# A mixture-of-experts decoder step: the last expert pair by column eighths, and its final norm with the root taken on token partitions

### What is the reference?

```python
def rmsnorm(x, g):
    xf = x.astype(jnp.float32)
    r = xf * lax.rsqrt(jnp.mean(xf * xf, axis=-1, keepdims=True) + EPS)
    return (r * g.astype(jnp.float32)).astype(x.dtype)
...
    def expert_block(args):
        xb, e = args
        g = jnp.minimum(xb @ lp['w_gate'][e] + lp['b_gate'][e], SWIGLU_LIMIT)
        u = jnp.clip(xb @ lp['w_up'][e] + lp['b_up'][e], -SWIGLU_LIMIT, SWIGLU_LIMIT)
        act = g * jax.nn.sigmoid(SWIGLU_ALPHA * g) * (u + 1.0)
        return act @ lp['w_down'][e] + lp['b_down'][e]
...
    h = rmsnorm(x, lp['g_ffn']) * (1.0 + sc_f) + sh_f
    x = x + gt_f * moe(h, lp)
...
    y_prompt = rmsnorm(yp, g_final)
    y_sample = rmsnorm(ys, g_final)
```

### What does the change do?

The down weights of every expert are laid out by eighths of the columns where they were by quarters. In the last pair the last two down units come in pieces of a half, a quarter and a quarter, and the product is taken in columns of two, two, two, one and one eighths. The combine of chunks 0 to 3 moves ahead of the last two units and uses three banks in turn. VectorE adds the result chunk by chunk, ScalarE squares each chunk and also multiplies it by the final gain. The sums of squares are taken with the squares as the stationary operand, so that they lie on token partitions (128 x 3); root and reciprocal act on those, and three matmuls with an identity spread the result to all partitions. VectorE multiplies two chunks at a time, GpSimd no longer takes part, and `yT` is stored with the partition as the outer axis.

```diff
-POOL_Y = 3
+EIGHTH = D // 8
+COMB = (0, 1, 7)
+SSB, RSTDB = 4, 3
...
-            def load_split(k, e, slots):
+            def load_split(k, e, slots, last):
                 w = [exp_source(k + s, e) for s in range(2)]
-                for part in range(2):
-                    c = slice(part * LOAD // 2, (part + 1) * LOAD // 2)
+                cuts = (0, LOAD // 2, 3 * LOAD // 4, LOAD) if last else (0, LOAD // 2, LOAD)
+                for part in range(len(cuts) - 1):
+                    c = slice(cuts[part], cuts[part + 1])
                     for s in range(2):
-                        done = exp_landed[slots[s]] if part == 0 else split_landed(k + s)
+                        done = (exp_landed[slots[s]], split_landed(k + s), lead_landed)[part]
                         sp.dma_start(ring[:, slots[s], c], w[s][:, c]).then_inc(done, 16)
...
-                        load_split(k, lambda s: es[s], [exp_slot(j, k + s) for s in range(2)])
+                        load_split(k, lambda s: es[s], [exp_slot(j, k + s) for s in range(2)], (q, k) == (LAST, PER - 2))
...
-            for first, last in ((POOL_Y, 5), (5, 7), (7, KC)):
-                store_y(first, last, last - POOL_Y)
+            for q in range(0, KC, 2):
+                store_y(q, q + 2, q // 2 + 1)
...
-            def down_part(p, slots, widths, ks, quarter=None, bank=None):
+            def down_part(p, slots, widths, ks, quarter=None):
                 wa, tiles = tiles_of(widths)
-                r = slice(0, 2) if quarter is None else slice(quarter, quarter + 1)
-                w = [ring[:, slots[2 * p + s], :].rearrange("p (r k n) -> p r k n", r=2, k=KC) for s in range(2)]
+                r = slice(0, 4) if quarter is None else slice(2 * quarter, 2 * quarter + 2)
+                w = [ring[:, slots[2 * p + s], :].rearrange("p (r k n) -> p r k n", r=4, k=KC) for s in range(2)]
                 for k in ks:
                     for c, s in tiles:
-                        if bank is None:
-                            o = ps[c, 4 + p, :].rearrange("p (r n) -> p r n", r=2)[:, r]
-                        else:
-                            o = ps[c, bank, 0:D // 4].rearrange("p (r n) -> p r n", r=1)
+                        o = ps[c, 4 + p, :].rearrange("p (r n) -> p r n", r=4)[:, r]
                         last = mm(o, A[:, k, c], w[s][:, r, k, :], False, k == KC - 1)
...
-            def last_down_bias():
-                mm(ps[:, 4, :], moe["pick"][0:NE, :], b_down[0:NE, :], True, False)
-                for quarter, bank in ((0, 5), (1, 6)):
-                    c = slice(quarter * D // 4, (quarter + 1) * D // 4)
-                    mm(ps[:, bank, 0:D // 4], moe["pick"][NE:2 * NE, :], b_down[NE:2 * NE, c], True, False)
+            def last_bias(first, n, bank):
+                half, at = first // 4, first % 4 * EIGHTH
+                rows = slice(NE * half, NE * (half + 1))
+                mm(ps[:, bank, 0:n * EIGHTH], moe["pick"][rows, :], b_down[rows, at:at + n * EIGHTH], True, False)
+            def last_columns(slots, first, n, bank, ks=range(KC)):
+                for k in ks:
+                    for s in range(2):
+                        c = slice(s * CAP, (s + 1) * CAP)
+                        w = ring[:, slots[first // 4 * 2 + s], :].rearrange("p (r k n) -> p r k n", r=4, k=KC)
+                        last = mm(ps[c, bank, 0:n * EIGHTH].rearrange("p (r n) -> p r n", r=n), A[:, k, c],
+                                  w[:, first % 4:first % 4 + n, k, :], False, k == KC - 1)
+                        if k == KC - 1 and (first + n) % 4 == 0:
+                            last.then_inc(exp_used, 1)
+                if (first + n) % 4:
+                    last.then_inc(down_half, 1)
...
-                last_down_bias()
+                for first, n, bank in ((0, 2, 4), (4, 2, 5), (6, 1, 6)):
+                    last_bias(first, n, bank)
                 product(1, 2, X, loads[third:2 * third], slots[third:2 * third], (2, 3), half_done=half_mm, q=q)
-                loads, slots, w = loads[2 * third:], slots[2 * third:], (CAP, CAP)
+                loads, slots = loads[2 * third:], slots[2 * third:]
...
                 def combine_last(ms):
                     for m in ms:
-                        mm(ps[:, m, 0:T], moe["y"][:, m * P:(m + 1) * P], moe["selT"]).then_inc(comb_mm, 1)
+                        if m >= len(COMB):
+                            pe.wait_ge(x2_ready, m - len(COMB) + 1)
+                        mm(ps[:, COMB[m % len(COMB)], 0:T], moe["y"][:, m * P:(m + 1) * P], moe["selT"]).then_inc(comb_mm, 1)
                 turn_half(0)
                 pe.wait_ge(actT_half, 1)
                 down_landed(0, loads, slots)
-                down_part(0, slots, w, range(0, KC // 2), 0)
+                last_columns(slots, 0, 2, 4, range(0, KC // 2))
                 turn_half(1)
                 turn_sel(q)
                 pe.wait_ge(actT_ready, q + 1)
-                down_part(0, slots, w, range(KC // 2, KC), 0)
+                last_bias(2, 2, 3)
+                last_bias(7, 1, 2)
+                last_columns(slots, 0, 2, 4, range(KC // 2, KC))
                 down_rest_landed(0, q)
-                down_part(0, slots, w, range(KC), 1)
+                last_columns(slots, 2, 2, 3)
+                pe.wait_ge(selT_ready, q + 1)
+                pe.wait_ge(half_copied, 3)
+                combine_last((0, 1, 2, 3))
                 down_landed(1, loads, slots)
-                down_part(1, slots, w, range(KC), 0, 5).then_inc(down_half, 1)
-                pe.wait_ge(selT_ready, q + 1)
-                pe.wait_ge(half_copied, 2)
-                combine_last((0, 1, 2, 3))
+                last_columns(slots, 4, 2, 5)
                 down_rest_landed(1, q)
-                down_part(1, slots, w, range(KC), 1, 6)
-                pe.wait_ge(half_copied, 3)
+                last_columns(slots, 6, 1, 6)
+                pe.wait_ge(half_copied, 4)
                 combine_last((4, 5))
+                pe.wait_ge(lead_landed, LAST_PIECES)
+                last_columns(slots, 7, 1, 2)
+                final_sums(0, (0, 1))
+                pe.wait_ge(half_copied, 5)
+                combine_last((6,))
+                final_sums(0, (2, 3))
                 pe.wait_ge(y_ready, q + 1)
-                combine_last((6, 7))
-            def final_sums(r):
-                pe.wait_ge(sq_sums, r + 1)
-                mm(ps[:, 0, 0:T], cn("ones"), y_sq[:, 0, :], True, False)
-                for m in range(4, KC):
-                    pe.wait_ge(f_sq, 4 * r + m // 2 + 1)
-                    last = mm(ps[:, 0, 0:T], cn("ones"), y_sq[:, m, :], False, m == KC - 1)
-                last.then_inc(meansq, 1)
+                combine_last((7,))
+            def final_sums(r, ms):
+                for m in ms:
+                    pe.wait_ge(f_sq, KC * r + m + 1)
+                    for t, (t0, n) in enumerate(TILES):
+                        for c in range(0, P, n):
+                            last = mm(ps[c:c + n, SSB, t:t + 1], y_sq[:, m, t0:t0 + n], cn("ones", P, 1),
+                                      (m, t) == (0, 0), m == KC - 1)
+                if m == KC - 1:
+                    last.then_inc(meansq, 1)
+            def spread_root(r):
+                pe.wait_ge(rstd_ready, r + 1)
+                for t, (t0, n) in enumerate(TILES):
+                    last = mm(ps[:, RSTDB, t0:t0 + n], rtok[0:n, t:t + 1].to_broadcast([n, P]), cn("ident", n, n))
+                last.then_inc(rstd_wide, 1)
...
-            final_sums(0)
+            final_sums(0, range(4, KC))
+            spread_root(0)
...
                 A(rstd[:, 0:1], eps, ACT.Sqrt)
+                def copy_columns(first, n, bank, done):
+                    A(moe["y"][:, first * EIGHTH:(first + n) * EIGHTH], ps[:, bank, 0:n * EIGHTH], ACT.Copy).then_inc(done, 1)
+                act.wait_ge(down_half, 2)
+                copy_columns(0, 2, 4, half_copied)
                 act.wait_ge(exp_used, q * PER + PER - 2)
-                A(moe["y"][:, 0:AW], ps[:, 4, :], ACT.Copy).then_inc(half_copied, 1)
-                act.wait_ge(down_half, 1)
-                A(moe["y"][:, AW:AW + 256], ps[:, 5, 0:256], ACT.Copy).then_inc(half_copied, 1)
-                squares_of(0)
-                squares_of(2)
+                copy_columns(2, 2, 3, half_copied)
+                for m in range(3):
+                    square(0, m)
+                    scale(m)
+                act.wait_ge(down_half, 3)
+                copy_columns(4, 2, 5, half_copied)
+                square(0, 3)
+                act.wait_ge(down_half, 4)
+                copy_columns(6, 1, 6, half_copied)
+                scale(3)
                 act.wait_ge(exp_used, q * PER + PER)
-                A(moe["y"][:, AW + 256:D], ps[:, 6, 0:256], ACT.Copy).then_inc(y_ready, 1)
-            def squares_of(q):
-                for m in range(q, q + 2):
-                    act.wait_ge(x2_ready, m + 1)
```

(127 more changed lines are left out.)

### What does the profiler show before the change?

How to read it: one execution, slowest core, us unless ns; L and a number is a source line. 1 busy time by engine, 2 the same in 40 slices (tenths; PEclk the granted TensorE clock), 3 DMA queues, 4 the chain that set the end, 5 groups by cost and what they waited for, 6 DMA issues and landing times.

```text
span 1176.5 us, 15771 instructions
## 1 busy us (share of the span) xinstructions
PE 1113.9 (95%) x6581; PEld 519.4 (44%) x6582; DVE 296.2 (25%) x687; ACT 154.1 (13%) x265; POOL 42.3 (4%) x53
## 2 busy tenths in 40 slices
PE   6999999999999999898989899999898999999995
PEld 2656546734444343434343434343434343434543
DVE  3345432512121221211212121212121212122234
ACT  1442233211010010100000010110100100001012
POOL 0040304000000000000000000000000000000001
PEclk9999999999999999999999999999999999999998
DMA  9583677789999999999999999999999999999992
GB/s 378 238 315 126 256 289 296 310 314 392 428 427 428 426 427 426 427 427 427 427 428 427 427 428 430 428 428 428 429 428 429 428 428 428 428 427 421 428 419 89
DMA packets 39080, 452.69 MB, mean 385 GB/s; under 512 B 4209, under 2 KB 6641, under 8 KB 7665
## 3 DMA queue, kind: packets, MB, share of 16 engines
q1 hardware_dynamic: 37872, 448.81, 90.9%
q0 software_dynamic: 752, 2.60, 0.6%
q10 hardware_dynamic: 400, 0.49, 0.1%
HBM read 447.98 MB, written 3.91 MB: 384 GB/s over the span
## 4 chain that ended last, share of the span: by engine, by line
PE 70%; DMA 26%; ACT 2%; DVE 1%; issue 1%; SPq 0%; DVEq 0%
PE ps L644 69%; DMA arena<-in_w_exp 23%; DMA arena<-in_w_front 3%; ACT arena L1477 1%; DMA arena<-in_xT 1%; PE ps L1136 1%; SPq L523 0%; DVE arena L1571 0%; PE ps L916 0%; DVE arena L2004 0%; DVE arena L2007 0%; PE ps L683 0%; DVE arena L1916 0%; PE ps L918 0%; ACT arena L1500 0%
## 5 line engine op out<-in xcount | busy, mean ns | idle before, releaser
L644 PE MATMUL ps<-arena 128*64 128x512 f32 (+10 forms) x6304 | 1079.4, 516 | 49.2 <-DMA arena<-in_w_exp 31.6
L644 PEld LDWEIGHTS ps<-arena 128*64 128x64 f32 (+4 forms) x6304 | 488.8, 146 | 629.8 <-issue 559.1
L1477 ACT ACTIVATE arena<-ps 128x1024 f32<-128x1024 f32 x45 | 45.9, 1024 | 514.2 <-PE ps L644 514.2
L1936 DVE TENSOR_SCALAR arena<-ps 128x1024 f32<-128x1024 f32 x15 | 18.4, 1223 | 264.3 <-PE ps L644 264.3
L1571 DVE TENSOR_TENSOR arena<-arena 128x1024 f32<-128x1024 f32 (+12 forms) x96 | 65.1, 698 | 51.2 <-ACT arena L1485 16.8
L1571 DVE TENSOR_TENSOR arena<-arena,ps 128x320 f32<-128x320 f32 (+2 forms) x128 | 59.0, 466 | 74.7 <-PE ps L644 69.4
L1944 DVE TENSOR_SCALAR arena<-ps 128x1024 f32<-128x1024 f32 x15 | 18.4, 1225 | 193.2 <-PE ps L644 193.2
L1485 ACT ACTIVATE arena<-arena 128x1024 f32<-128x1024 f32 x16 | 16.9, 1057 | 248.6 <-DVE arena L1936 228.8
L2212 POOL TENSOR_SCALAR arena<-arena 128x320 f32<-128x320 f32 x3 | 3.2, 1078 | 952.2 <-DVE arena L1571 952.2
L1929 DVE COPY arena<-arena 128x64 f32 (+3 forms) x32 | 5.0, 193 | 124.3 <-PE ps L644 124.3
L1922 DVE TENSOR_SCALAR arena<-arena 128x64 f32<-128x64 f32 (+3 forms) x96 | 22.9, 306 | 0.0
(11 more groups left out here) (157 smaller groups left out, 191.8 us busy)
## 6 DMA issues: line engine op xcount, KB each, us to landing
arena<-in_w_exp SPq DMA_DIRECT2D x178, 2048.0 KB, 23.5
arena<-in_w_front SPq DMA_DIRECT2D x38, 1024.0 KB, 10.0
arena<-in_w_exp SPq DMA_DIRECT2D x28, 1024.0 KB, 23.1
arena<-in_s0T SPq DMA_DIRECT2D x1, 2048.0 KB, 13.8
out_ssmsT<-arena POOLq DMA_DIRECT2D x4, 512.0 KB, 7.1
arena<-in_xT SPq DMA_DIRECT2D x1, 1280.0 KB, 6.5
arena<-in_vec SPq DMA_DIRECT2D x1, 898.0 KB, 18.6
out_yT<-arena SPq DMA_DIRECT2D x2, 320.0 KB, 3.7
```

The lines of the kernel that those rows point to most:

```text
L644: return pe.matmul(o, l, r, start=start, stop=stop, skip_group_check=True)
L1477: A(moe[name].rearrange("p (a b) -> p a b", a=2), ps[:, bank:bank + 2, :], ACT.Copy).then_inc(done, 1)
L1936: V.tensor_scalar(halves("g"), blocks(0), LIMIT, None, ALU.min).then_inc(g_ready, 1)
```

### How fast was the old version?

| | before |
|---|---|
| time, median of 3 runs | 1178.01 us (1177.96 to 1179.23) |
| span of the profiled execution | 1176.5 us |
| TensorE matmuls busy | 1113.9 us (95%) |
| VectorE busy | 296.2 us (25%) |
| ScalarE busy | 154.1 us (13%) |
| GpSimd busy | 42.3 us (4%) |
| DMA, mean over the span | 385 GB/s |
| chain that ended last | PE 70%, DMA 26%, ACT 2%, DVE 1% |

### Faster or slower?

The edit hardly moved the run time (+0.31%).

The changed kernel takes 1182.15 us (median of 7 runs, 1179.75 to 1183.33) where the kernel before takes 1177.96 us (7 runs, 1176.74 to 1179.23). The ratio is 1.0031, 95% interval [1.0021, 1.0041]: slower by 2.5 to 4.8 us, a third of a percent. The profiled execution took 1182.39 us and its span is 1180.4 us, against 1176.5 us before.

A forecast was written before the change was run, and what follows sets the result against it. The prediction took the end to be bound by a nearly unbroken TensorE, then a serial tail to the last store. With 3.3 us off and about 3 us back, it forecast 1177.5 us, from 1174.2 to 1180.2.

The forecast's parts named there:

- TensorE works almost without a break: Kernel's end, past the weight stream: TensorE busy from 1149.62 to 1164.63, then a serial tail of root, reciprocal and products.
- The overlap: Last chunk: only a part of 4.2 us added on TensorE hides under VectorE's and ScalarE's work; about 3 us comes back.
- The price of the sums: New sums of squares on TensorE: 0.75 us a chunk, 6 us for eight, where five 320-column matmuls took 2.9 us.
- 2.3 us less: Serial tail: root, reciprocal, spreading matmuls and four products take about 4.8 us where 7.1 us stood.
- Perhaps 1 us: Combines of the first four chunks move into the 0.80 us wait for weights; with smaller gaps, worth perhaps 1 us.
- Bias matmuls and narrow columns: TensorE: two more bias matmuls cost 0.3 us; the last two eighths, 128 columns per weight load, cost 0.8 us more.
- Smaller last transfers: Last down-weight pieces: smaller transfers bring little, as TensorE is busy with other work when the last one lands.
- The rival named for the slower side: New sums and narrow columns hide behind nothing, broadcast-weight matmuls run slowly: 1181 us; slower was given 0.18.

### Why was the prediction wrong?

The kernel was forecast at 1177.5 us, no real change, and measured 1182.15 us where the kernel before took 1177.96 us. The main cause of the slowdown is the new sums of squares: 64 passes of TensorE with one streamed column each, which took 6.9 us in front of the root where ten passes of 320 columns had taken 3.2 us, and under which TensorE's clock fell to half. With the sums and the root put back and all else of the change kept, the kernel took 1176.80 us, ratio 0.9996 to the kernel before; with the sums of seven of the eight chunks left out, 1176.23 us.

Two steps of the prediction failed most: it counted 1.2 us of the added TensorE work as hidden, and none was; and it put nothing for TensorE's clock, whose fall to half cost 1.9 us.

- **"TensorE works almost without a break" to the root.** Right, and this makes the sums dear. From the first combine (the matmuls that spread the experts' result over the tokens) to the root TensorE had no idle time in the changed kernel, so each pass added moved the root back. The sums of chunks 0 to 3, placed ahead of the last two combines, moved the last residual back too: with the sums of seven chunks left out, its last addition began 12.4 us after the first combine instead of 15.2 us.
- **The overlap: a step that failed.** Of 4.2 us put on TensorE, 1.2 us was to hide under VectorE's and ScalarE's work on the last chunk. TensorE's added work measured 4.7 us (3.8 us for the sums, 0.6 us for bias matmuls, 0.3 us for narrow columns), and the way from VectorE's first clip of the last pair (the mark, before which the kernels do the same work) to the root grew by 4.5 us, from 27.3 to 31.9 us; the 0.2 us between the two is a shorter wait. Nothing was hidden: ScalarE's last square was done at 1167.52 us, when TensorE still had all of chunk 6 to sum before it came to chunk 7.
- **The price of the sums was right, at full clock.** They were put at 0.75 us a chunk, 6 us in all. A chunk took 0.75 us at full clock, 0.094 us a pass on average over the two widths of stationary operand (128 and 64 tokens). The Trainium skill, "TensorE: Matmul & The Clock Gate", section "LDWEIGHTS (loading the stationary operand)", puts a weight load at its number of stationary columns over 1.2, in ns, which is 107 and 53 ns for the two widths here, an estimated 0.64 us for the eight loads of a chunk. The trace is 0.11 us above that, so the estimate comes near but is not the whole price.
- **Planes that need not be on TensorE.** Eight planes are summed where five had been: VectorE's addition of the first four squares had kept three planes off TensorE, and the change dropped it. With that addition put back in VectorE's idle time (1.35 us of work), 24 passes went, the way from first combine to root fell from 19.1 to 16.0 us, and the kernel took 1177.85 us, ratio 1.0000.
- **The clock was not in the forecast: the other step that failed.** It fell to half 2.9 us before the root. At half clock a chunk's sum took 1.25 us instead of 0.75 us, 1.1 us more in all. The spreading matmuls took 1.84 us instead of the 0.9 us forecast, a figure that no row stood behind; with the same sums streaming 128 columns the clock held at 1.00, and the spreading took 1.07 us. So half clock cost 0.8 us there, and 1.9 us in all. The run with 128 columns was no faster for it (1180.61 us, first combine to root 20.2 us), since its passes were dearer by 2.1 us.
- **"2.3 us less" in the tail.** Root to last product went from 7.1 to 5.4 us, 1.7 us less. Root and reciprocal were sized right (0.26 and 0.18 us, with the hand-overs 0.5 us), the four products were better than forecast (3.02 us for 3.2 to 4.0 us), the spreading was 0.9 us dearer than forecast. Little of the gain belongs to the token root: with root and reciprocal of 320 columns put back, root to the end of the span took 10.8 us against 10.25 us, so it is worth 0.5 us while the spreading runs at half clock, and the products gave the rest.
- **"Perhaps 1 us" from combines in the wait for weights.** It was 0.2 us: the wait of 0.80 us before became a wait of 0.60 us for ScalarE's copy.
- **Bias matmuls and narrow columns.** The two more bias matmuls cost 0.6 us (0.3 us forecast). The two single eighths took 3.9 us for 64 passes against 3.6 us for one quarter's 32, 0.3 us more (0.8 us forecast).
- **Smaller last transfers.** As forecast, no gain: after the first combine TensorE waits for no weights, so nothing depended on the last piece.

The sum on the profile, from the mark on, is 0.6 us and 3.9 us more, 1.6 us less, 2.9 us in all, inside the measured 2.5 to 4.8 us. The forecast's terms came to 0.3 us less. The 3.2 us between them are 1.2 us not hidden, 1.9 us of clock and 0.8 us of the combines' gain that did not come, less 0.7 us of smaller terms. Another 1.0 us of the two profiled spans arose by 90 us in the front, which the change does not touch; that mark moved by almost 5 us between profiles of kernels alike up to there. Whether any of it is systematic was not tried.

The rival named for the slower side (the sums and narrow columns hide behind nothing, the spreading runs slowly, 1181 us) is the one that came, in mechanism and nearly in time; the slower side was given 0.18. It did not name the clock, which made the spreading slow.

### What carries over to other kernels?

A sum over partitions with the data as stationary operand streams one column but pays a weight load for each tile and pass, so price it by loads, not by columns: here 64 passes took 6.9 us, 1.1 us of it from a halved clock, where ten wide passes took 3.2 us. Two groups whose instructions run interleaved can't be added by their busy times, which count shared stretches twice; cut windows instead. Before sums move to the engine that sets the end, add planes on an engine that is idle there. Read the single durations of a group before its mean is used as a price, since one stalled instruction can make the mean.

### What was not expected of the hardware?

The five products of the kernel before, 0.87 us each by their mean, are four of 0.54 us and one of 2.49 us. The view of that source line (duration ns min/median/max, first and last start):

```profile
L2007 DVE SCALAR_TENSOR_TENSOR arena<-arena x5: 537/540/2492, 1167.4 to 1171.2; 128x320 f32<-128x320 f32 x5
```

The long one spans GpSimd's product, in the timeline of GpSimd in the same execution:

```profile
1167.52 2.50 POOL L2215 TENSOR_TENSOR arena<-arena 128x960 f32<-128x960 f32 x1 [7.19 <-DVE arena L2004]
```

VectorE's second product ran 2 us longer than the others just while GpSimd ran, so the three chunks given to GpSimd cost VectorE 1.95 us, where they would have taken 1.6 us on it at 0.54 us each. With GpSimd out, and the gain multiplied in by ScalarE beforehand, eight chunks took 3.02 us on VectorE alone, less than the 4.34 us for five. The Trainium skill, "SBUF — State Buffer", section "SBUF: two separate sides", says that VectorE and GpSimd share a pair of ports, held by one of them for a whole instruction, also by a VectorE operation with two inputs in SBUF against a GpSimd operation that reads SBUF. The 2.49 us beside GpSimd's 2.50 us agree with it; no run here separates the two any further.

TensorE's clock fell to half with no idle time on it: from 1161.89 us to the fall at about 1167.3 us it was busy throughout with one-column passes, but for two combines of 0.64 us. In the run with the same passes against 128 columns the clock stayed at 1.00 through all the sums.
